# Sample scores of two K tiles at one place, and K tiles turned four halves to a step

**Trace summary.** The page is one execution under the profiler, slowest core; times in us unless marked ns, Lnnn a source line. Parts: engine busy times, 40 slices in busy tenths (PEclk is TensorE's granted clock), DMA queues, the critical chain, the costliest instruction groups (busy, mean ns, idle before and its releaser), DMA issues.

```text
span 2958.4 us, 47539 instructions
## 1 busy us (share of the span) xinstructions
PE 2865.0 (97%) x21361; PEld 2725.7 (92%) x21361; DVE 1357.4 (46%) x1749; ACT 783.7 (26%) x1238; POOL 137.3 (5%) x225
## 2 busy tenths in 40 slices
PE   7999999999999999999998998998999999999999
PEld 6999999999999999999996666666999999999999
DVE  5754543444444444645504555556344444444444
ACT  5443522111111111322215444444231111111111
POOL 1010000000000000200011111110000000000000
PEclk9999999999999999999999999999999999999999
DMA  5120311111111111222338667663211111111111
GB/s 188 44 66 18 105 57 43 43 43 44 43 43 43 44 43 50 98 73 89 117 114 279 194 219 250 211 186 119 71 43 43 43 44 43 43 43 43 43 44 61
DMA packets 126249, 253.80 MB, mean 86 GB/s; under 512 B 7585, under 2 KB 88693, under 8 KB 125536
## 3 DMA queue, kind: packets, MB, share of 16 engines
q1 hardware_dynamic: 112960, 189.29, 19.9%
q0 software_dynamic: 11776, 56.96, 5.9%
q10 hardware_dynamic: 1312, 4.52, 0.4%
HBM read 222.72 MB, written 28.02 MB: 85 GB/s over the span
## 4 chain that ended last, share of the span: by engine, by line
PE 81%; DVE 2%; DMA 2%; ACT 2%; SPq 1%; issue 0%; POOL 0%; POOLq 0%; ACTq 0%
PE psum L223 58%; PE psum L459 10%; PE psum L1847 3%; PE psum L1904 2%; PE psum L1862 2%; PE psum L1826 2%; DMA cache_tile<-in_cache_k 1%; PE psum L1875 1%; ACT smp_kt L1958 1%; SPq L1797 1%; DVE h_lo L289 1%; PE psum L1908 0%; DVE att_pt L2029 0%; PE psum L1928 0%; PE psum L1851 0%
## 5 line engine op out<-in xcount | busy, mean ns | idle before, releaser
L223 PE MATMUL psum<-h_hi,w_hi 128*128 128x364 f32 (+1 forms) x2592 | 575.0, 330 | 10.0 <-DVE h_lo L289 5.1
L223 PE MATMUL psum<-h_lo,w_hi 128*128 128x364 f32 (+1 forms) x2592 | 571.4, 328 | 0.0
L223 PE MATMUL psum<-h_hi,w_lo 128*128 128x364 f32 (+1 forms) x2592 | 568.6, 328 | 0.0
L223 PEld LDWEIGHTS psum<-h_hi,w_hi 128*128 128x128 f32 x2592 | 448.5, 188 | 13.7 <-issue 10.6
L223 PEld LDWEIGHTS psum<-h_lo,w_hi 128*128 128x128 f32 x2592 | 449.0, 188 | 0.0
L223 PEld LDWEIGHTS psum<-h_hi,w_lo 128*128 128x128 f32 x2592 | 448.8, 188 | 0.0
L205 ACT ACTIVATE w_hi<-w_raw 128x2048 fp32r<-128x2048 f32 x96 | 183.5, 1911 | 666.7 <-PE psum L223 614.3
L459 PE MATMUL psum<-w_hi,h_hi 128*128 128x256 f32 (+1 forms) x1152 | 326.8, 284 | 3.9 <-DVE h_lo L289 3.9
L459 PE MATMUL psum<-w_hi,h_lo 128*128 128x256 f32 (+1 forms) x1152 | 324.3, 281 | 0.0
L459 PE MATMUL psum<-w_lo,h_hi 128*128 128x256 f32 (+1 forms) x1152 | 323.7, 281 | 0.0
L1469 DVE TENSOR_TENSOR x_res<-x_res,psum 128x1092 f32<-128x1092 f32 x176 | 227.2, 1291 | 198.1 <-PE psum L223 198.1
(11 more groups left out here) (310 smaller groups left out, 3215.4 us busy)
## 6 DMA issues: line engine op xcount, KB each, us to landing
cache_tile<-in_cache_k SPq DMA_DIRECT2D x64, 512.0 KB, 9.8
cache_tile<-in_cache_v SPq DMA_DIRECT2D x64, 512.0 KB, 3.8
w_raw<-in_w_ffn_gate SPq DMA_DIRECT2D x22, 1024.0 KB, 5.1
w_raw<-in_w_ffn_up SPq DMA_DIRECT2D x22, 1024.0 KB, 5.1
w_raw<-in_w_ffn_down SPq DMA_DIRECT2D x22, 1024.0 KB, 4.8
w_raw<-in_w_in_att SPq DMA_DIRECT2D x12, 1024.0 KB, 7.2
w_raw<-in_w_in_rec SPq DMA_DIRECT2D x10, 1024.0 KB, 5.0
park_x<-x_res POOLq DMA_DIRECT2D x2, 4368.0 KB, 14.5
```

Source lines behind the costliest of these rows:

```text
L223: mm = pe.matmul(PS[:, bank + c, 0:n], st[:, slot, wc:wc + P], mv[:, k, c * CW:c * CW + n], start=(i < NCH), stop=(i >= 3 * NCH * nk - NCH))
```

**Timings so far.**

- Median of three runs: 2961.8 us (2959.56 to 2964.61)
- Profiled execution: 2960.46 us
- Its span: 2958.4 us
- TensorE busy (matmul): 2865.0 us, 97%
- VectorE busy: 1357.4 us, 46%
- ScalarE busy: 783.7 us, 26%
- Mean granted clock of TensorE: 0.994

**Task.**

```python
def dilated_gather(q, kall, vall, d, span):
    ...
    kg = kall[:, kidx]
    vg = vall[:, kidx]
    s = jnp.einsum('bshd,bsjhd->bhsj', q, kg) * (q.shape[-1] ** -0.5)
    s = s - alibi_slopes()[:, None, None] * (d * j)[None, None, :]
    s = jnp.where(valid[None, None], s, -jnp.inf)
    m = jnp.max(s, axis=-1, keepdims=True)
    p = jnp.exp(s - m)
    den = jnp.sum(p, axis=-1)
    o = jnp.einsum('bhsj,bsjhd->bshd', p, vg) / den.transpose(0, 2, 1)[..., None]
    ...
# three patterns (window, dilation): (128, 1), (512, 4), (2048, 16), combined by their denominators
```

**Patch.** The table of K halves turned by each step goes from 4, 4, 3, 3, 3, 3 in steps 0 to 5 to 4, 4, 4, 0, 4, 4. The sample scores of a batch go from ten places, one tile each, to five places behind round 3, two tiles each. The number of turns, copies and score matmuls stays as it was.

```diff
-    K_AT = (0, 4, 8, 11, 14, 17, 20, 20, 20)
-    SCORED = {(0, 2): (0,), (0, 3): (1,), (1, 2): (2,), (1, 3): (3,), (2, 2): (4,), (3, 1): (5,), (3, 3): (6,), (4, 2): (7,),
-              (5, 1): (8,), (5, 3): (9,)}
+    K_AT = (0, 4, 8, 12, 12, 16, 20, 20, 20)
+    SCORED = {(0, 3): (0, 1), (1, 3): (2, 3), (2, 3): (4, 5), (4, 3): (6, 7), (5, 3): (8, 9)}
```

**Estimate beforehand.** The prediction took TensorE to bound the attention stage; added waits of about +24 us less 6 us for saved switches gave about +18 us, so 2980 us, between 2957 and 2996.

**Effect.** The kernel now needs 0.77% more time.

The changed kernel took 2986.14 us (median of 6 runs, 2976.69 to 2989.27) beside 2961.85 us for the kernel before in the same session: a ratio of 1.0077, with a 95% interval of 1.0062 to 1.0091. By this ratio the change made the kernel about 23 us slower. Its profiled execution took 2987.11 us, with a span of 2985.0 us and a mean granted clock of 0.989.

The account below looks back on a forecast made before the run.

Parts of the forecast that it names:

- Slower, by a wait and not by work: Attention stage: no work added, only TensorE's and ScalarE's order changed; about +18 us in all, slower given 0.68.
- The saving of about 6 us from five fewer places: Score matmuls, eight batches: each place fewer saves 0.15 us for leaving and entering their form, about 6 us in all.
- About 0.45 us on the first two steps: First two steps of a batch: scores that filled the wait for the fourth copy now follow it, about 0.45 us each.
- The fourth copy 1.2 to 1.5 us late in the two steps with long rows: Steps with six and eight blocks, newly given a fourth half: its copy lands 1.2 to 1.5 us after TensorE could use its bank.
- The sixth step: Sixth step of a batch: about 0.5 us of added cost.
- the step without K halves: Step of a batch that turns no K halves: it waits a little for VectorE, no size given.
- 1.5 us a batch for waits that vanish: Taken off the added waits of some 4.5 us a batch: existing waits of 1.5 us that vanish.
- the forecast of 21 to 26 us: Attention stage, seven full batches: total net cost of the added waits, with 7.3 us of waits on K copies already present.
- The sum, +18 us: Whole kernel: cost of +24 us less the saving of 6 us, about +18 us.
- the cost of about 3 us a batch: Attention steps: some 4.5 us a batch of added waits less 1.5 us that vanish, about 3 us over seven full batches.
- The other side, 2955 us, with the copies in the shadow of the weighted sums: Rival: ScalarE does the fourth copy during the long weighted sums, no wait grows, only saved switches remain, 2955 us; faster given 0.17.

**Why the prediction was right.**

**The main cause.** In each of five steps of a batch ScalarE copies the fourth K half (half of a tile of cached keys that TensorE has turned into one of two PSUM banks) only behind the second exponential, and TensorE's second turn of probabilities waits for the bank which that copy empties. The change gave three more steps a fourth half, two of them with long exponentials, and moved away the scores that had filled part of the gap. TensorE's wait for these copies grew from 7.3 to 28.4 us. With nothing changed but that copy, put ahead of the exponential, the changed kernel fell from 1.0077 to 0.9988 of the kernel before (2956.55 us): the whole loss and a little more. The same edit in the kernel before was worth only 5.2 us, so some 21 us of the gain undo what the change brought. With the scores alone put back to ten places the changed kernel took 1.0037 of the kernel before (2971.45 us): about half of the loss comes with the turns and half with the scores' new place.

**Slower, by a wait and not by work.** The prediction said that the change adds no work but a wait behind ScalarE's order, and gave 2980 us, between 2957 and 2996. Measured were 2986.14 us. The mechanism and the direction held.

**The saving of about 6 us from five fewer places.** It held. Two tiles' scores take 1.01 us in one place and 0.57 and 0.58 us in two, 0.14 us for each of 40 merged places. The Trainium skill (TensorEngine Tiling (Array Packing), section Key Properties) says that a change of tiling mode drains TensorE; the trace agrees in so far as the scores, which use four column groups, are 0.14 us cheaper for each return to full-width turns that is left out.

**About 0.45 us on the first two steps.** It was near where it could be read: the waits shown in the second step of a batch grew by 0.50 us, from 0.39 to 0.25 and 0.64 us. The step went from 7.03 to 7.46 us with one place of scores fewer, so its cost ahead of that saving of 0.14 us is 0.57 us. The first step holds waits for cache tiles, and its length cannot be compared; its waits for K copies went from 0.28 to 0.25 and 0.53 us where they show. With the scores alone put back to ten places the second step was 7.02 us again.

**The fourth copy 1.2 to 1.5 us late in the two steps with long rows.** Waits of 0.25 and 0.74 us in the step with six blocks, and of 0.25 and 0.96 us in that with eight, together 0.99 and 1.21 us: the one below the forecast and the other at its low end, in the waits shown. The sixth step showed 0.25 and 0.21 us, as forecast at about 0.5 us, and the step without K halves waited 0.39 us for VectorE. The prediction took off 1.5 us a batch for waits that vanish; those that went were at most two of 0.25 us for K copies and one of 0.35 us for VectorE, 0.85 us. These two errors pull in opposite directions, so that the waits for K copies grew by 21.1 us in all, near the forecast of 21 to 26 us, is in part luck.

**The size.** The sum, +18 us, was mis-sized by about 6 us by the medians (+24.3 us), the cost of about 3 us a batch being the term that was too small. The waits shown do not account for it: a wait among the turns costs 0.16 to 0.17 us more than its bracket shows. Eight turns took 1.07 us in a row and 1.24 us without the wait that split them. In the five steps that repeat, the second to the sixth of a batch, the waits shown for K copies and VectorE grew from 1.24 to 3.93 us, by 2.69 us, and four merged places saved 0.56 us, yet the steps grew by 2.92 us. What is left, 0.79 us a batch or some 5.5 us in seven, is close to 0.16 us for each of the five waits that these steps have more. It is worked out from the step lengths; no run isolates it. The start of the stage, which the sum left out, cost about 2 us more.

**The other side, 2955 us, with the copies in the shadow of the weighted sums.** It did not happen as the kernel stands: the weighted sum stands before the third and fourth halves are turned, so it shades only the first two copies and the first exponential. With the copy put ahead of the second exponential the time was 2956.55 us. That this is near 2955 us is luck: the figure counts saved switches alone, while the same edit also takes 5.2 us off the kernel before.

**The clock.** The mean granted clock of the profiled execution was 0.989, lower than the 0.994 of before, and could be taken for the cause. It does not explain the steps that grew: their lengths come back within 0.02 us in seven batches. The kernel with the copy moved had a mean of 0.991 over its ten runs, the changed kernel 0.991 over its six, and they are 26 us apart. The clock has a share at the start of the stage: after waits of 1.92 us for a copy and 1.99 us for a transfer of the prompt's keys TensorE was granted the lower level (0.50) from 1580 to 1592 us, and the prompt's second step took 14.66 us instead of 8.92 us. In the kernel before, waits of 1.54 us and 0.98 us at this place were not followed by a lower clock. The traces of all three kernels with the new table of K halves show this step at 14.30 to 15.07 us, those of the two with the old table at 8.92 us. As the turns ahead of it got 4.4 us shorter, little is left of it in the total, and moving the copy did not change it. How much of it is the clock and how much the wait for the transfer, no run separates.

**What to carry to other kernels.**

Before work is gathered to save switches, look at what it was filling: a group that stands between a producer and a short buffer ring may be paying for itself by hiding a copy. When the number of items in a step changes, go through the other engines' fixed order too, as a rule such as "the first two, then one, then the rest" is tuned to a count. Here moving one copy ahead of an exponential was worth 26 us, more than the 6 us that the gathering could save, and with it gathering brought nothing that could be measured in the time of the kernel.

**What the runs showed that was not expected.**

A short wait cost more than the idle time that the trace shows: four turns that stand behind a wait and before another took about 0.65 us, and half of eight in a row 0.54 us. The ends of matmuls in a trace are modelled, so the distance between two starts is the safer measure; whether the difference arises before the wait or behind it no run shows. And the attention steps that don't wait for transfers repeat to 0.02 us over seven batches, while the times of whole executions of the changed kernel spread over 12.6 us; comparing steps told the kernels apart more sharply than the medians did.
